# SSD groups' sums of squares: one fp32 product replaced by two fp32r passes over a high and a low part

### What does this kernel compute?

```python
yh = yh + xh * d_skip                                  # SSD scan plus skip
yg = (yh.reshape(bsz, L, D_INNER) * silu(z)).reshape(bsz, L, SSM_GROUPS, D_INNER // SSM_GROUPS)
yg = _rmsnorm(yg).reshape(bsz, L, D_INNER) * ssm_norm_g
# _rmsnorm(t): t * rsqrt(mean(t * t, axis=-1) + 1e-6)
y_ssm = yg @ w_ssm_proj
mix = (sigmoid(g_ssm) * y_ssm + sigmoid(g_mla) * y_mla) @ w_out
```

### What was edited?

The sum over partitions of each group is no longer one fp32 matmul. After `square_add(g)`, ScalarE casts the sum to float32r (`square_high(g)`, into `sqs_r[:, 1, :]`, the memory of the second half of `sqs`, whose content has been added by then), GpSimd subtracts the cast from the sum in place (`sqs_r[:, 0, :]`), and TensorE multiplies float32r ones by the high part and then by the low part into the same bank. A float32r copy of the ones (`ones_r`, in memory of `kab`, which the attention stage no longer needs) is made once by ScalarE ahead of group 0.

`square_high(g)` is the last instruction of ScalarE's group g. The subtraction is the last instruction of GpSimd's group g. On TensorE, `square_sums(g)` for g = 1 to 6 moves from the end of group g to group g+1, behind its first chunk z(2g+2) and ahead of `tokens(g+1,0)`; for groups 0 and 7 it keeps its place. The semaphore `ln_w`, free until the last layer norm, is renamed `pool_rows` and counts the subtractions as well.

```diff
+        ones_r = at("ones_r", [P, P], end[0] - P * 4, F32R)
...
+        sqs_r = at("sqs_r", [P, 2, T], end[0] - 2 * T * 4, F32R)
...
             def square_sums(g):
-                pe.wait_ge(sq_sum, g + 1)
+                pe.wait_ge(sq_done, 2 * g + 3)
                 if g:
                     pe.wait_ge(std_done, g)
-                pe.matmul(ps_ss[:, 0:T], ones, sqs[:, 0, :], start=True, stop=True).then_inc(ss_done, 1)
+                pe.matmul(ps_ss[:, 0:T], ones_r[:], sqs_r[:, 1, :], start=True, stop=False)
+                pe.wait_ge(pool_rows, g + 1)
+                pe.matmul(ps_ss[:, 0:T], ones_r[:], sqs_r[:, 0, :], start=False, stop=True).then_inc(ss_done, 1)
...
                 pe.wait_ge(silu_done, XB + GROUPS + g + 1)
+                if g >= 2:
+                    square_sums(g - 1)
                 tokens(g, 0)
...
                     dense(("m", g - 1, 1), out, o_rows, 8, False, True)
-                    square_sums(g)
                 else:
                     dense(("z", 2), open_turn(("z", 2)))
             out = open_turn(("m", GROUPS - 1, 0))
+            square_sums(GROUPS - 1)
...
+            def square_high(g):
+                act.wait_ge(sq_sum, g + 1)
+                act.copy(sqs_r[:, 1, :], sqs[:, 0, :]).then_inc(sq_done, 1)
...
             sample_decays(0)
+            act.copy(ones_r[:], ones).then_inc(sq_done, 1)
             for g in range(GROUPS):
...
                 if g:
                     ahead(("m", g - 1, 1))
+                square_high(g)
...
             def square_add(g):
-                dve.wait_ge(sq_done, g + 1)
+                dve.wait_ge(sq_done, 2 * g + 2)
...
                 pool.dma_start(o_ssm[:, g].rearrange("q p c -> p q c"), s_out[:, g % 2, :, :]
                                ).then_inc(s_stored[g % 2], 16)
+                pool.wait_ge(sq_done, 2 * g + 3)
+                pool.tensor_tensor(sqs_r[:, 0, :], sqs[:, 0, :], sqs_r[:, 1, :].bitcast(F32), ALU.subtract).then_inc(pool_rows, 1)
```

More of the change, by code:

```diff
@@ L367, in layer_program @@
             "mix_g", "mix_t", "mix_hi", "mix_lo", "ax_in", "ax_done")
-        ln_run, ln_sq, ln_pe, ln_cm, ln_xb, ln_step, ln_std, ln_w0, ln_w, ln_z = sems(
-            "ln_run", "ln_sq", "ln_pe", "ln_cm", "ln_xb", "ln_step", "ln_std", "ln_w0", "ln_w", "ln_z")
+        ln_run, ln_sq, ln_pe, ln_cm, ln_xb, ln_step, ln_std, ln_w0, pool_rows, ln_z = sems(
+            "ln_run", "ln_sq", "ln_pe", "ln_cm", "ln_xb", "ln_step", "ln_std", "ln_w0", "pool_rows", "ln_z")
         gb_hi, gb_lo, e_hi, e_lo, u_step, u_evac, d_evac, ah_step, ah_done = sems(
@@ L1941, in _ @@
             scaled_rows(2, 2)
-            dve.wait_ge(ln_w, 2)
+            dve.wait_ge(pool_rows, GROUPS + 2)
             scaled_rows(4, 2)
-            dve.wait_ge(ln_w, 3)
+            dve.wait_ge(pool_rows, GROUPS + 3)
             scaled_rows(6, 1)
-            dve.wait_ge(ln_w, 4)
+            dve.wait_ge(pool_rows, GROUPS + 4)
             scaled_rows(7, 1)
@@ L2105, in _ @@
             for b in range(4, KB):
-                pool.tensor_tensor(d2[:, b, :], d2[:, b, :], lnt[:, 1, 3, :], ALU.add).then_inc(ln_w, 1)
+                pool.tensor_tensor(d2[:, b, :], d2[:, b, :], lnt[:, 1, 3, :], ALU.add).then_inc(pool_rows, 1)
 def _constants(np):
```

### What does the profiler show before the change?

The page is one execution under the profiler, slowest core; times in us unless marked ns, Lnnn a source line. Parts: engine busy times, 40 slices in busy tenths (PEclk is TensorE's granted clock), DMA queues, the critical chain, the costliest instruction groups (busy, mean ns, idle before and its releaser), DMA issues.

```text
span 800.4 us, 15380 instructions
## 1 busy us (share of the span) xinstructions
PE 787.9 (98%) x6175; PEld 759.8 (95%) x6175; DVE 587.9 (73%) x971; ACT 479.9 (60%) x840; POOL 96.1 (12%) x196
## 2 busy tenths in 40 slices
PE   8999999999999999999999999999999999999995
PEld 7998999999899899999999999999999999999994
DVE  5997956836845768988989887875698887655452
ACT  5893854855655678566575664444548887633432
POOL 0235112022013001111000100000000000001212
PEclk9999999999999999999999999999999999999998
DMA  8559356256346335555455544655545555555531
GB/s 305 176 181 360 106 162 209 82 159 198 117 125 194 131 108 180 156 181 158 145 174 177 178 145 137 225 158 163 165 154 173 163 158 162 174 165 159 163 128 59
DMA packets 37704, 132.38 MB, mean 165 GB/s; under 512 B 4785, under 2 KB 5697, under 8 KB 37377
## 3 DMA queue, kind: packets, MB, share of 16 engines
q1 hardware_dynamic: 31104, 109.49, 43.5%
q0 software_dynamic: 5760, 20.06, 7.8%
q10 hardware_dynamic: 768, 1.84, 0.6%
HBM read 127.17 MB, written 4.08 MB: 164 GB/s over the span
## 4 chain that ended last, share of the span: by engine, by line
PE 95%; DMA 2%; DVE 1%; ACT 1%; issue 0%; SPq 0%; ACTq 0%; DVEq 0%
PE ps_acc L453 18%; PE ps_acc L454 18%; PE ps_acc L455 18%; PE ps_row L454 3%; PE ps_row L453 3%; PE ps_row L455 3%; PE ps_tr L453 2%; PE ps_cb L454 2%; PE ps_tr L454 2%; PE ps_tr L455 2%; PE ps_cb L455 2%; PE ps_cb L453 2%; DMA wraw<-in_wst 1%; PE ps_acc L580 1%; PE ps_ss L642 1%; PE ps_s L642 1%
## 5 line engine op out<-in xcount | busy, mean ns | idle before, releaser
L1355 DVE TENSOR_TENSOR wlo<-wraw,whi 128x1024 fp32r<-128x1024 f32 x203 | 247.1, 1223 | 131.3 <-ACT whi L950 130.5
L950 ACT CAST whi<-wraw 128x1024 fp32r<-128x1024 f32 x203 | 212.1, 1046 | 133.5 <-DMA wraw<-in_wst 133.0
L453 PE MATMUL ps_acc<-xh,whi 128*128 128x288 f32 x560 | 170.8, 305 | 0.5 <-DVE mixm L1688 0.5
L454 PE MATMUL ps_acc<-xl,whi 128*128 128x288 f32 x560 | 165.2, 295 | 0.0
L455 PE MATMUL ps_acc<-xh,wlo 128*128 128x288 f32 x560 | 165.1, 295 | 0.0
L453 PEld LDWEIGHTS ps_acc<-xh,whi 128*128 128x128 f32 x560 | 105.3, 188 | 8.2 <-issue 6.9
L454 PEld LDWEIGHTS ps_acc<-xl,whi 128*128 128x128 f32 x560 | 105.4, 188 | 0.4
L455 PEld LDWEIGHTS ps_acc<-xh,wlo 128*128 128x128 f32 x560 | 105.3, 188 | 0.0
L1410 DVE SCALAR_TENSOR_TENSOR cv<-xp,vec,cv 128x292 f32<-128x292 f32 x96 | 50.1, 522 | 16.2 <-ACT cv L1012 13.9
L453 PE MATMUL ps_acc<-o_h,whi 128*128 128x288 f32 x128 | 39.1, 305 | 0.0
L454 PE MATMUL ps_acc<-o_l,whi 128*128 128x288 f32 x128 | 37.8, 295 | 0.0
(11 more groups left out here) (461 smaller groups left out, 2289.1 us busy)
## 6 DMA issues: line engine op xcount, KB each, us to landing
wraw<-in_wst SPq DMA_DIRECT2D x203, 512.0 KB, 3.5
rows<-rows_p POOLq DMA_DIRECT2D x8, 512.0 KB, 4.5
v_raw<-in_wst POOLq DMA_DIRECT2D x8, 512.0 KB, 6.2
side<-in_ukT POOLq DMA_DIRECT2D x8, 256.0 KB, 4.1
side_v<-in_ukT POOLq DMA_DIRECT2D x8, 256.0 KB, 3.8
out_ssm<-s_out POOLq DMA_DIRECT2D x8, 256.0 KB, 2.6
x<-in_xT ACTq DMA_DIRECT2D x4, 288.0 KB, 4.5
ax<-in_xT POOLq DMA_DIRECT2D x1, 1152.0 KB, 6.1
```

Of the source, the lines that this page charges most:

```text
L453: pe.matmul(out, w, mh, start=first, stop=False)
L454: pe.matmul(out, w, ml, start=False, stop=False)
L950: act.copy(whi[:, s % RING, :], wraw[:, s % RING, :]).then_inc(split_hi, 1)
L1355: tt(wlo[:, s % RING, :], wraw[:, s % RING, :], whi[:, s % RING, :].bitcast(F32), ALU.subtract).then_inc(split_lo, 1)
```

### How long did it take before?

| what | value |
|---|---|
| time, median of 3 runs | 802.61 us (801.77 to 803.90) |
| the profiled execution's own time | 802.23 us |
| its span, first to last instruction | 800.4 us |
| TensorE busy | 787.9 us (98%) |
| VectorE busy | 587.9 us (73%) |
| ScalarE busy | 479.9 us (60%) |
| GpSimd busy | 96.1 us (12%) |
| SSD stage in the span | about 305 to 498 us |

### What was expected?

TensorE, busy 98% of the span, was taken as the bound. Group 0's wait +2.74, z5's wait -0.49 and seven cheaper sums -1.6 gave +0.65 us: 802.9 profiled, 803.3 median; 8-in-10 range 800.5 to 805.6.

### Faster or slower?

Change in run time: +0.21%.

| kernel | median | executions | lowest and highest |
|---|---|---|---|
| before | 802.15 us | 21 | 801.60 to 803.90 |
| changed | 804.10 us | 21 | 802.49 to 805.25 |

The ratio is 1.0021, with a 95% interval of 1.0015 to 1.0027. That is a loss that can be measured, and it lies within the 0.3% that the forecast counts as no change. The profiled execution of the changed kernel took 802.9 us, with a span of 801.1 us (before 802.23 and 800.4).

What follows compares the result with a forecast made beforehand.

Steps and rivals of the forecast that it cites:

- the 0.3% that the forecast counts as no change: Whole kernel: about 2.4 us can't be told from no change; under 800.2 is faster, over 805.0 slower.
- The new wait of group 0: ScalarE's cast waits for VectorE's addition, delaying the Silu of z2 and gs1: TensorE late by 2.74 us.
- The copy of ones: ScalarE, ahead of group 0: 0.2 us passed on to VectorE's addition, bounds 0 and 0.31.
- The matmuls: TensorE's sum per group: two float32r passes take 0.26 us instead of 0.49, saving 0.23.
- The old wait before z5: TensorE's wait for VectorE's read of m(0,0)'s bank is swallowed by the lateness: 0.49 us back, bounds 0 to 0.49.
- VectorE beside GpSimd: Subtraction delays decay_log by 0.51 to 0.81 us, costing nothing; rival: over 1.02 delays z(2g+1), groups 2 to 7, 806.2, 13%.
- The sum: Whole kernel: +2.74 - 0.49 - 1.6 = +0.65 us, 802.9 for the profiled execution, 803.3 as a median.
- the clock: Rival: TensorE's idle stretch before gs1 halves the clock for the next chunk, 3.15 us more, 806.4; 4%.
- the forecast's own range: Whole kernel: 802.0 to 805.0 us, the forecast given 60%.
- passes as dear as the old sum: TensorE's sums: the wait between the passes makes them cost 0.49, saving nil; raises the range's upper end by 1.6 us.
- a granted clock under 1.00 around 335: Sign that the forecast is wrong: the clock falls behind TensorE's idle stretch before gs1.

Runs made afterwards that it cites:

- The wait alone: Kernel before, with ScalarE in group 0 waiting for VectorE's addition of the squares, no cast, no passes: median 805.51 us, ratio 1.0041.
- the repeat: Changed kernel measured again on another chip against the kernel before: median 803.48 us, ratio 1.0014.
- the filled kernel: Changed kernel plus 16 useless float32r matmuls in TensorE's two idle stretches ahead of gs1: 803.15 us, ratio 1.0012; again on another chip 802.96, 1.0010.

### Why was the prediction right, and where it was off?

**The new wait of group 0: right, in cause and size.** Step by step, in the changed kernel's rows: the addition ended at 329.66 (329.21 + 0.45), which without the stage's 0.19 is 329.47, forecast 329.5. From the cast to the next instruction 0.34, forecast 0.35. The cast of gm1 0.95, forecast 0.95. Decays to Silu 3.11 (330.99 to 334.10), forecast 3.13. From there to gs1 0.46, forecast 0.49. gs1 at 334.37, forecast 334.42. The copy of ones passed on 0.19 (gs0 later by 0.38, less 0.19), forecast 0.2. The wait alone brings the loss, and without it there is a gain.

One row was read wrongly on the way. The wait of the earlier trace rows is that of gs0 at 313.24, as the earlier trace rows shows; gs1 waited for nothing in the kernel before. What the argument needs holds all the same: from the Silu's start to gs1 it takes 0.46 where gs1 waits for it, so gs1 could have begun at 331.65, and it began at 331.68. The cover was 0.03 us.

What the forecast said of its form was off: it announced one wait of about 2.5 us before gs1. It came in two, 1.16 before `tokens(1,1)` on VectorE, and 1.08 before gs1 on ScalarE. VectorE is late there because its low part of gm1, at 331.12, waits 1.46 us for the late cast, so the first wait is the same lateness by another way. The idle times are less than what was lost. By starts, the transposes come 1.45 after the second pass instead of 0.13, and gs1 1.63 after them instead of 0.24 (the first matmul of gs1 after the transposes in the kernel before): 1.32 and 1.39, together 2.71. With the 0.2 of the copy, and less the 0.23 of the cheaper sum, that is the 2.69.

**The matmuls: right.** From the first pass at 354.25 to the transposes at 354.52 are 0.27 us, forecast 0.26, in place of 0.49 (less a step).

**The old wait before z5: gone as forecast, but the term was too small and the reason only half.** z5 has no wait and is later by 1.82 (355.64 - 0.19 - 353.63), forecast 2.74 - 0.49 - 0.23 = 2.02. The term was taken too small, since it was read as the idle time. By starts, z5 comes 0.14 after the last product ahead of it in the changed kernel (355.50 to 355.64), and in the kernel before it came 0.80 after this one:

```profile
352.83 0.31 PE L757 MATMUL ps_cb<-xc 128*128 128x32 f32 x2
```

So the wait cost 0.66, and 2.69 - 0.66 - 0.23 gives 1.80. And the lateness of TensorE isn't the only thing that removes it. The prediction looked at GpSimd's loads from group 1 on only, and said that they aren't moved; behind group 0's subtraction they are, by 1.25 us (0.19 of it the stage's). In the changed kernel z4's cast at 338.45 waits for no load, where it waited until 339.56. Held back alone, by 2.5 us, the loads let the chunk z4 land earlier and remove this wait in the kernel before too. That those loads compete with z4's load for the DMA engines is the likely reason; it wasn't measured by itself. The reason given, that mixm isn't pushed because it stands behind TensorE's own outputs(1), is not what the rows show: in the kernel before mixm hung on z4's load, by ScalarE's squares and VectorE's addition.

**VectorE beside GpSimd: the size was as forecast, and costs nothing.** The eight operations took 2.80 us instead of 2.19, 0.61 more, forecast 0.51 to 0.81; without the subtraction they take 2.19 again. Mixm ended 0.42 ahead of z9 (404.34 to 404.76), where it had 1.25; no wait, and without the subtraction the time is the same. So that rival falls, by a margin of 0.42 us.

**The sum: right for an execution at full clock.** +0.65 was forecast; the two profiled executions differ by 0.67 in time and 0.7 in span. That they agree so closely is in part luck: 0.19 of it lie ahead of the stage, where nothing was changed, and the change itself costs about 0.5, less than forecast mainly by the 0.17 by which the wait before z5 was taken too small.

**The term that was mis-sized: the clock.** The prediction gave 4% to a granted clock that falls behind the idle stretch, and priced it at the whole chunk, 3.15 us, in each execution. It doesn't happen in each. In those where it was seen, about 11 steps of gs1 run at the lower level, and it costs 1.3 us. In the result 11 of 21 executions lay at 804.1 to 805.25 us, all with a mean clock of 0.993 or 0.994, and the ten below with 0.995 or 0.996; the median, 804.10, is the lowest of the 11. On the second chip 3 of 11 lay there. So 804.1 came about otherwise than forecast, and that it lies in the forecast's own range of 802.0 to 805.0 is luck: the upper end was argued with passes as dear as the old sum, which they aren't, and a granted clock under 1.00 around 335 is among the prediction's own signs of being wrong.

The middle of the executions below 804.1 is 803.14 in the result and 803.19 in the repeat, 0.99 and 0.96 above the kernel before, and the filled kernel lies 0.99 and 0.73 above it. That is about 0.3 more than the forecast; what makes it stays open.

What falls away in the prediction is its use of the earlier trace rows: a stretch where TensorE worked 1.75 of 4 us and the clock stayed doesn't show that it stays elsewhere. That row also ends just short of a fall. In the same trace TensorE works another 0.87 of 2 us and then nothing, and the clock goes to about half:

```profile
792.00:794.00 2.00, 0.87 (x8) 0.72 (x7) 1.48 (x4) 0.61 (x2) 2.00 (x3) 1.00 0.00 0
794.00:796.00 2.00, 0.00 (x0) 0.00 (x0) 1.96 (x5) 2.00 (x5) 0.54 (x1) 0.53 0.31 118
```

The five profiles of the changed kernel show no slow step behind the idle stretch in four and some 11 in one. The Trainium skill (TensorE: Matmul & The Clock Gate, "Part 1: The HAM clock gate") says of a kernel's start that the same kernel can show different numbers of slow matmuls from run to run; here the number differs in the middle of a kernel.

The fall was seen directly in one profile of the changed kernel and in one of the wait alone. That the other executions above 804.1 us have the same cause is inferred. For it speak the filled kernel, which has none of them in 22 executions, and the mean clock. The mean clock is the weaker sign, since it says nothing of the place: 0.994 also occurs in the kernel before, from 801.66 us on, though 0.993 doesn't in the 77 executions of it that ran beside the experiments, and one execution without the subtraction took 804.46 us at 0.996.

### What carries over to other kernels?

Work that is moved to an engine waits there in order: look for the one iteration in which the order of its source differs (here group 0, where the addition comes after decay_log), since a wait that costs nothing seven times can cost more than the whole gain the eighth time. A new idle stretch of TensorE should be priced twice, once for itself and once for a slower clock behind it in a part of the executions; a single profile can miss the second price, as that of the result did here, and the median then lies elsewhere. What a wait costs is read from starts: here 0.66 and 2.71 us where the idle time says 0.49 and 2.24. When an engine's queue gets a new instruction, look at what its DMAs behind it meet in every iteration, the first included.

### What did the runs show of the hardware that was not expected?

- Behind two idle stretches of 1.16 and 1.08 us with three transposes between them the granted clock went to about half in one of five profiled executions and stayed at 1.00 in the other four; in the kernel with the wait alone it fell behind 0.60 and 1.08 us. It came back while gs1 still ran.
- 16 matmuls whose result nobody reads, put into idle time, cost nothing in the start of gs1 (334.44); none of the 22 executions with them took over 803.9 us, where 14 of 32 without them took 804.1 and more.
- The load of z4 was used from 339.56 when GpSimd's loads of decay rows (512 KB) began at 329.93, and from 335.82 when they began at 332.42: loads of another queue that start 2.5 us later let this one be used 3.7 us sooner.
